# A two-layer, two-stream inference step: another order for the second layer's head groups and modulation pieces

### What is the reference?

```python
def block(x, cvec, l, ctx):
    mod = (jax.nn.silu(cvec) @ ada_w[l] + ada_b[l])[:, None, :]        # 1024 x 6144
    sh1, sc1, g1, sh2, sc2, g2 = jnp.split(mod, 6, axis=-1)
    o, new = token_mixer(rms_norm(x, norm1_g[l]) * (1 + sc1) + sh1, lw, ctx)
    x = x + g1 * o
    x = x + g2 * channel(rms_norm(x, norm2_g[l]) * (1 + sc2) + sh2, l)  # SwiGLU, then 8 experts, top 2
    return x, new

def token_mixer(xn, lw, ctx):
    aq, ak, av, bq, bk, bv, bo, bg, cq, ckv, ckr = jnp.split(xn @ lw['w_in'], IN_SPLITS, axis=-1)
...
    # A: attention of 6 heads (stream 1 also reads 128 cached keys), B: mLSTM, C: latent attention
    o = jnp.concatenate([oa.reshape(b, s, A_Q), ob.astype(oa.dtype), oc.reshape(b, s, C_OUT)], axis=-1)
    return o @ lw['w_out'], new
```

### What does the change do?

The second layer has a first phase of its own. Group A of stream 1 (four pieces) stands among the pieces of stream 0's group C, and with it the small gates and norms l1 and c1; one half of the input projection that stood ahead of B0's fourth piece comes later. The nine modulation pieces of the first phase go to the second phase, which then holds all eighteen, among B1 and C1 and the output projection of stream 0. The fifth modulation group now uses stream 0's banks 2 and 3, and TensorE waits for the end of stream 0's group C ahead of it (the comparison becomes >=). The first layer's list is the same. The loads follow the list.

```diff
-PHASE_1 = """
+PHASE_1 = {0: """
 A0 i1 A0 i1 A0 i1 A0 B0 i1 B0 i1 n1 B0 i1 i1 B0 B0 t0 i1 C0 t0 i1 C0 t0 i1 C0 a a a a a C0 g1 a C0 a a C0 a C0
-"""
+""", 1: """
+A0 i1 A0 i1 A0 i1 A0 B0 i1 B0 i1 n1 B0 i1 B0 B0 t0 i1 C0 t0 t0 i1 C0 i1 C0 i1 A1 A1 C0 g1 C0 l1 c1 A1 C0 A1 C0
+"""}
...
 """, 1: """
-A1 l1 a A1 a c1 a A1 a A1 B1 a B1 a B1 o0 o0 B1 B1 C1 t1 a C1 t1 t1 C1 o0 a o0 C1 a C1 o0 C1 r0 r0 C1
+a a B1 a a B1 a B1 a a a o0 o0 B1 B1 a C1 a t1 C1 t1 t1 a C1 o0 a a o0 a C1 a C1 a a o0 C1 r0 r0 a C1
 """}
-PLAN = [PHASE_1.split() + PHASE_2[l].split() for l in range(2)]
+PLAN = [(PHASE_1[l] + PHASE_2[l]).split() for l in range(2)]
...
-                    if g == g_after_1[g > early_of[0]]:
+                    if g == g_after_1[g >= early_of[0]]:
                         wait("oC", 2 * (g >= early_of[0]) + 1)
```

### Where does the old version spend its time?

How to read it: one execution, slowest core, us unless ns; L and a number is a source line. 1 busy time by engine, 2 the same in 40 slices (tenths; PEclk the granted TensorE clock), 3 DMA queues, 4 the chain that set the end, 5 groups by cost and what they waited for, 6 DMA issues and landing times.

```text
span 1686.7 us, 19576 instructions
## 1 busy us (share of the span) xinstructions
PE 1537.3 (91%) x6992; PEld 1176.5 (70%) x6992; DVE 1165.5 (69%) x1197; ACT 917.5 (54%) x789; POOL 62.9 (4%) x109
## 2 busy tenths in 40 slices
PE   4998889999798777899999999999999999999992
PEld 1554457888555545788788788888888888887882
DVE  2254554444436453698888888888888888888883
ACT  1212134344131311677777777777777777777770
POOL 6000000000000000100000000000000000000001
PEclk8988899999898888799999999999999999999996
DMA  9959977865286953799999999999999999999972
GB/s 310 356 162 415 328 241 251 264 213 165 72 252 193 363 200 125 275 366 384 369 373 382 365 381 369 377 381 361 384 376 364 382 384 366 365 388 369 374 301 87
DMA packets 189642, 524.21 MB, mean 311 GB/s; under 512 B 10528, under 2 KB 71088, under 8 KB 183456
## 3 DMA queue, kind: packets, MB, share of 16 engines
q1 hardware_dynamic: 163952, 492.34, 79.4%
q0 software_dynamic: 7344, 20.72, 3.6%
q10 hardware_dynamic: 18304, 10.60, 2.0%
HBM read 506.02 MB, written 17.60 MB: 310 GB/s over the span
## 4 chain that ended last, share of the span: by engine, by line
PE 79%; DVE 7%; ACT 6%; DMA 3%; issue 3%; POOL 0%; ACTq 0%; DVEq 0%; POOLq 0%
PE PS L561 20%; PE PS L563 20%; PE PS L562 20%; PE PS L635 7%; PE PS L567 4%; PE PS L850 3%; DVE parts L1894 2%; ACT parts L1323 2%; DMA ring<-in_w_in 1%; ACT arena L1153 1%; PE PS L581 1%; PE PS L665 1%; PE PS L649 1%; DMA ring<-in_ada_w 1%; PE PS L753 1%
## 5 line engine op out<-in xcount | busy, mean ns | idle before, releaser
L1894 DVE TENSOR_TENSOR parts<-ring,parts 128x2048 fp32r<-128x2048 f32 x336 | 766.1, 2290 | 125.6 <-ACT parts L1323 124.9
L1323 ACT ACTIVATE parts<-ring 128x2048 fp32r<-128x2048 f32 x336 | 643.9, 1919 | 217.6 <-PE PS L563 216.9
L561 PE MATMUL PS<-parts 128*128 128x512 f32 x1608 | 635.7, 395 | 27.4 <-DVE parts L1898 8.6
L563 PE MATMUL PS<-parts 128*128 128x512 f32 x1608 | 630.2, 392 | 0.0
L562 PE MATMUL PS<-parts 128*128 128x512 f32 x1608 | 630.2, 392 | 0.0
L561 PEld LDWEIGHTS PS<-parts 128*128 128x128 f32 x1608 | 304.2, 189 | 96.9 <-DVE parts L1894 21.9
L563 PEld LDWEIGHTS PS<-parts 128*128 128x128 f32 x1608 | 303.9, 189 | 65.0
L562 PEld LDWEIGHTS PS<-parts 128*128 128x128 f32 x1608 | 304.3, 189 | 62.6
L635 PE MATMUL PS<-ring,xnT 128*128 128x420 f32 (+1 forms) x320 | 126.8, 552 | 3.9 <-DMA ring<-in_w_in 2.3
L1447 DVE TENSOR_TENSOR parts<-ring,parts 128x2048 fp32r<-128x2048 f32 x33 | 75.4, 2288 | 52.4 <-PE PS L563 50.9
L635 PEld LDWEIGHTS PS<-ring,xnT 128*128 128x128 f32 x320 | 63.6, 205 | 56.5 <-issue 49.4
(11 more groups left out here) (288 smaller groups left out, 883.9 us busy)
## 6 DMA issues: line engine op xcount, KB each, us to landing
ring<-in_moe_w SPq DMA_DIRECT2D x336, 1024.0 KB, 7.1
ring<-in_ada_w SPq DMA_DIRECT2D x48, 1024.0 KB, 12.6
ring<-in_w_in SPq DMA_DIRECT2D x32, 840.0 KB, 6.0
ring<-in_ffn_w SPq DMA_DIRECT2D x44, 512.0 KB, 4.7
ring<-in_w_out SPq DMA_DIRECT2D x16, 1024.0 KB, 7.8
ring<-in_ffn_w SPq DMA_DIRECT2D x11, 1024.0 KB, 4.8
expert_rows<-zeros ACTq DMA_DIRECT2D x17, 512.0 KB, 4.2
ring<-in_w_in SPq DMA_DIRECT2D x8, 832.0 KB, 4.8
```

Of the source, the lines that this page charges most:

```text
L561: mm(out, s_hi, m_hi, start=start, stop=False)
L563: return mm(out, s_lo, m_hi, start=False, stop=stop)
L1323: A(w_hi(j), slot(n), ACT.Copy).then_inc(hi_ready, 1)
L1894: TT(w_lo(j, 3), slot(W0 + j), w_hi(j).bitcast(f32), ALU.subtract).then_inc(split_done, 1)
```

### How long did it take before?

| | |
|---|---|
| median of 3 runs | 1692.98 us (1685.77 to 1695.02) |
| profiled execution, its own time | 1688.25 us |
| span of its trace | 1686.7 us |
| busy: TensorE / VectorE / ScalarE | 1537.3 / 1165.5 / 917.5 us |
| input projection of the second layer begins | 455.59 us |
| group C of stream 0, second layer, ends | 561.48 us |
| group B of stream 1, second layer, begins | 576.36 us |
| output projection of stream 1, second layer, begins | 641.79 us |
| mean granted TensorE clock | 0.953 |

### Faster or slower?

Change in run time: -0.33%.

The kernel after takes 1686.27 us (median of 16 runs, 1679.14 to 1694.95); the kernel before took 1693.76 us in 16 runs beside it. The ratio is 0.9967 with a 95% interval of 0.9951 to 0.9983, so the change makes the kernel 0.33% faster: 5.6 us, between 2.9 and 8.3. (The medians lie 7.5 us apart, inside that interval.) The profiled execution took 1685.88 us with a span of 1684.3.

What follows compares the result with a forecast made beforehand. The prediction took the second layer's mixer, from input projection to last group, as bound by latency. Overlapping group A gives -15 us, exposed later pieces +6: -9 us, about 1684 us, range 1676 to 1692.

Steps and rivals of the forecast that it cites:

- about 15 us leave the path: Second layer's mixer: stream 1's group A runs beside stream 0's group C, in its waits, taking about 15 us off the path.
- C ends about where it did: Stream 0's group C, second layer: gain from absent modulation pieces is taken back by shared ScalarE and VectorE; end unchanged.
- the two softmaxes' sharing: Groups A and C overlapped: their softmaxes share ScalarE and VectorE, taking back the gain from loads that idled TensorE 3.8 us.
- The price of the later pieces, 6 us: Behind group A: 12 more pieces, 13.6 us of TensorE; two ahead of B and a few others exposed, 6 us.
- idle time there: TensorE idle 22 us in two windows, some 16 behind group A; the pieces' unexposed rest hides in waits.
- The step on the loads: Modulation weights for the later pieces: loads are no limit, as seven are in the ring when the pieces start.
- The way to a slower kernel: Nearly all 13.6 us of pieces land on the path and shared engines stretch C by 5 us: 1697 us; slower 0.07.

### Why the prediction came out as it did

The forecast was 1684 us with a range of 1676 to 1692, 9 us less than before. Measured were 1686.27 us, 5.6 us less by the ratio (2.9 to 8.3). The direction and the range held; the gain was taken too large. Two terms of the sum were off, in opposite directions: a cost of 6.5 us that it put at nothing, and a price of 6 us that came to 3.7. That they partly cancel is luck.

**Main cause of the gain: group A of stream 1 runs inside stream 0's group C.** Before, A stood alone for 14.9 us between C's end (561.48 us) and the begin of stream 1's group B (576.36). With A put back behind C, and everything else as in the change, the kernel took 1694.9 us, a ratio of 1.0015 to the kernel before (0.9991 to 1.0039) where the change has 0.9967. From C's up-projection (its first products) to the begin of B it was 47.65 us, against 42.29 with the overlap. So the step "about 15 us leave the path" held. TensorE had the same work there (32.87 and 32.23 us) at nearly the same mean clock (0.74 and 0.76), so the difference is idle time that the overlap fills. Taking the modulation pieces out of C gave nothing by itself: C became 1.5 us shorter than before (26.94 against 28.44), and A, with two pieces among its steps instead of four, took 20.71 us at a granted clock of 0.66, where before it took 14.9 at 1.00.

**The step that failed: "C ends about where it did".** The prediction let the two softmaxes' sharing cancel against the pieces that went away, and had no term for TensorE's clock. C ended 6.5 us later, at 568.01 us. After the transposes of C's heads TensorE stood idle for 4.70 us, because ScalarE does A's exponentials first; before, modulation pieces lay between the steps of C. Behind that idle time the granted clock was 0.52, and behind a second wait, of 2.2 us, it was 0.50, that is 1.2 GHz instead of 2.4. The scores of C took 2.94 us, the 36 products with the values 7.93, the two pieces ahead of B 3.64. With 9 products that nothing reads put into the idle time the clock was 1.00 throughout, the same three took 1.62, 4.22 and 1.92 us, and from C's up-projection to B it was 35.28 us instead of 42.29. ScalarE still did A's exponentials ahead of C's copy there, so 6.8 of these 7.0 us are the clock. The whole kernel came to a ratio of 0.9910 (0.9879 to 0.9940), which lies clear of the 0.9967 of the change (0.9951 to 0.9983). The Trainium skill says in "TensorE: Matmul & The Clock Gate", Part 1: "the default state is throttled, and activity releases the throttle." The windows agree, with 0.50 to 0.53 behind the waits and 1.00 with the waits filled.

Sharing was the smaller part. At the full clock C ended 32.8 us after its up-projection began (524.93 to 557.70), against 28.4 before. Of the 4.3 us between them 2.8 are a half block of the input projection, which stood ahead of the up-projection before, so it does not make C end later. What is left is 1.5 us: by this estimate C would have ended about where the prediction had it, had the clock stayed up. These 1.5 us are what sharing cost less what the absent pieces gave back; no run takes the two apart.

The small norms that VectorE did ahead of the copy of A's weights cost the wait of 2.2 us. With them moved behind C the stretch was 35.47 us, 6.8 shorter and not 2.2, since the products behind the wait then ran at the full clock too (4.25 us). From B to stream 1's output projection that run was 1.6 us longer than the change (66.25 against 64.62). The whole time of that run, ratio 0.9945 (0.9923 to 0.9967), would by itself be consistent with the wait alone.

**The price of the later pieces, 6 us, was too high, in two parts.** Ahead of B, two pieces and B's first four small products took 4.50 us, of which 1.7 were the low clock of the pieces. Behind B, ten more pieces cost nothing: from B to the output projection of stream 1 it was 65.43 us before and 64.62 after, with 48.05 and 55.63 us of work on TensorE at a clock of 0.87 and 0.95. Together that is 3.7 us. The prediction counted on idle time there, and it was there; it did not see that the filling also raises the clock. With most of the work of six of these pieces left out, the stretch was 68.74 us at a clock of 0.85 in the one profile of that run. The 4.1 us came where five of the six pieces are missing (40.59 against 36.48 us); ahead of them the two profiles agree within 0.01 us.

**The step on the loads held.** TensorE did not wait for a load of modulation weights in this stretch after the change. The 11.70 us that one load had in the chain before were worth little: TensorE had idled 3.8 us for it and another.

**The way to a slower kernel did not come.** The prediction named 1697 us, if nearly all 13.6 us of the pieces came onto the path and C became 5 us longer. The second half came true, with 6.5 us; the first did not.

One gap stays open. In the two profiles the output projection of stream 1 begins 4.66 us earlier, and the experts 2.9 us earlier (691.61 against 694.54 us for the first work on their weights), nearly all of it because the first half of the output projection took 8.77 us instead of 7.11. The granted clock over those 8.77 us was 0.81, and 1.00 before. The runs as a whole give 5.6 us with an interval that holds both numbers; one profile of each kernel can't say more.

### What carries over to other kernels?

In a stretch of short dependent products, pieces of unrelated work between them also keep TensorE's clock up; moving them away can nearly double the duration of what stays (7.93 against 4.22 us here). When two chains are laid beside each other, look in the new trace for where TensorE now stands idle and at the granted clock of the next window, before the blame goes to the engines that are shared. A piece's cost can't be read from its duration alone: ten more cost nothing in one place, and leaving most of six out there did not make the stretch shorter.

### What did the runs show of the hardware?

- Work that nothing reads can pay: 9 products of 128x512 in fp32 into a PSUM bank that is not in use at that time, placed where TensorE waits, took the stretch from 42.29 to 35.28 us. Twice as many overran the gaps and lost it again (44.17 us). One was recorded as two instructions and took 0.86 us (3.44 us for four) at the full clock.
- The same wait can cost twice: one of 2.2 us, once removed, gave 6.8 us in its stretch, as the products behind it ran at the full clock (4.25 us instead of 7.93).
- The clock differs between executions of one kernel, and the time goes with it: of the 16 runs of the kernel after, the shortest (1679.14 us) had a mean granted clock of 0.957 and the longest (1694.95 us) 0.946.
